# One order of steps per engine, tile 0 right behind projection unit 8, and three more buffers, in a decoder layer of attention and RWKV-7

## What was changed

Each engine now has its own list: a head, a pattern that is repeated for every tile, and a tail. Steps that did several things are split: `s{k}` on TensorE into `a{k}` (next GX) and `b{k}` (next E), `lab` into `lab` and `lak`, `rx`, `abk`, `exps`, `cum` and others into single instructions. Tile 0 follows unit 8, among units 9 to 19. `lora_a` goes to bank 4 (tile 0: bank 3) instead of 3. `ET` has two pairs of buffers; the squares of the keys go to `e1` instead of `k2`, the raw b to `rt` instead of `aa`, `rn_T` to `gs`, and units 9 to 13 use `z_own` instead of `z_tmp`.

```diff
-ITERATION = [
-    ("ln", 0), ("lab", 0), ("tr_k", 0), ("lakv", -1), ("kv0", -1), ("lora", 1), ("as0", -1),
-    ("s0", 0), ("ssq", 1), ("u0", -1), ("sig", 1), ("s1", 0), ("bu0", -1), ("cum", 1), ("rnT", 1), ("mid", 1),
-    ("s2", 0), ("as1", -1), ("kv1", -1), ("rx", 1), ("exps", 1), ("s3", 0), ("u1", -1), ("dpe", 1),
-    ("s4", 0), ("bu1", -1), ("abk", 1), ("own_rk", 1), ("tr_v", 1), ("s5", 0), ("tr_b", 1),
-    ("gs", 1), ("tanh", 2),
-]
+PE_HEAD = [
+    ("proj", 9), ("proj", 10), ("lora", 0), ("proj", 11), ("ssq", 0), ("proj", 12), ("proj", 13), ("rnT", 0),
+    ("proj", 14), ("rx", 0), ("proj", 15), ("tr_v", 0), ("proj", 16), ("proj", 17), ("proj", 18), ("lab", 0),
+    ("ln", 0), ("lora", 1), ("proj", 19), ("lak", 0), ("a0", 0), ("ssq", 1), ("b0", 0), ("tr_b", 0), ("lakv", 0),
+    ("a1", 0), ("rnT", 1), ("b1", 0), ("rx", 1), ("a2", 0), ("b2", 0), ("tr_k", 0), ("a3", 0), ("b3", 0), ("tr_v", 1),
+    ("b4", 0),
+]
+PE_TILE = [
+    ("a4", 0), ("as0", 0), ("tr_b", 1), ("a5", 0), ("kv0", 0), ("lab", 1), ("u0", 0), ("ln", 1), ("lak", 1),
+    ("lora", 2), ("a0", 1), ("b0", 1), ("bu0", 0), ("ssq", 2), ("a1", 1), ("b1", 1), ("tr_k", 1), ("kv1", 0),
+    ("as1", 0), ("a2", 1), ("rnT", 2), ("b2", 1), ("rx", 2), ("u1", 0), ("a3", 1), ("b3", 1), ("lakv", 1), ("bu1", 0),
+    ("tr_v", 2), ("b4", 1),
+]
+PE_TILES = 6
+DVE_TILE = [
+    ("kt", 1), ("E0", 1), ("G0", 1), ("Lak", 1), ("aa0", 2), ("xw0", 2), ("ET0", 1), ("st0", 0), ("xw2", 2),
+    ("ssm", 2), ("ET1", 1), ("cs", 2), ("dm", 2), ("ET2", 1), ("kk", 2), ("t2", 2), ("ET3", 1), ("st1", 0),
+    ("ET4", 1), ("at", 2), ("k2", 2),
+]
+ACT_TILE = [
+    ("tw", 3), ("ksq", 2), ("LX0", 1), ("xw1", 2), ("aa1", 2), ("LX1", 1), ("Ktok", 1), ("R1", 0), ("rnTe", 2),
+    ("LX2", 1), ("e2", 2), ("U1", 0), ("LX3", 1), ("dpe", 2), ("pe", 2), ("Vtok", 2), ("LX4", 1), ("R0", 1),
+    ("TT", 1), ("Btok", 2), ("U0", 1), ("pm", 2),
+]
+POOL_TILE = [
+    ("dp", 1), ("kka", 1), ("bt", 1), ("pca", 1), ("kx", 2), ("Sd0", 0), ("pcb", 1), ("rn", 2), ("Sd1", 0),
+    ("aa2", 2),
+]
...
-    "lora": [("lora_w", 7), ("lora_a", 3)], "ssq": [("ss", 7)], "rnT": [("rnT", 7)], "rx": [("rx", 7)],
+    "lora": [("lora_w", 7), ("lora_a", 4)], "ssq": [("ss", 7)], "rnT": [("rnT", 7)], "rx": [("rx", 7)],
-    "ln": [("ln0", 2), ("ln1", 3)], "lab": [("lab0", 0), ("lab1", 1)],
+    "ln": [("ln0", 2), ("ln1", 3)], "lab": [("lab0", 0), ("lab1", 1)], "lak": [("lak0", 0), ("lak1", 1)],
...
-        ET = [r(f"ET{i}", square) for i in range(2)]
+        ET = [[r(f"ET{b}{i}", square) for i in range(2)] for b in range(2)]
...
+        k_sq, b_raw = e1, rt
...
-            for n in range(N_SHIFT):
+            for n in range(N_ALL):
                 low_half(n + AHEAD)
...
             def lab(t):
+                need("bt", t + 1)
+                need("at", t + 1)
                 for g in range(2):
                     wait_bank(pe, f"lab{g}", t)
-                for a, c, g, cols in blocks():
-                    product(squares(bank(f"lab{g}"))[seat(g, c), a, :], halves(bt, g)[:, a, rows(c)],
-                            halves(at[t % 2], g)[:, a, rows(c)])
-                need("kt", t + 1)
                 o = [None, None]
                 for a, c, g, cols in blocks():
-                    o[g] = product(upper_squares(bank(f"lab{g}"))[rows(c), a, :], halves(kt, g)[:, a, rows(c)],
+                    o[g] = product(squares(bank(f"lab{g}"))[seat(g, c), a, :], halves(bt, g)[:, a, rows(c)],
                                    halves(at[t % 2], g)[:, a, rows(c)])
...
+            def lak(t):
+
+                need("kt", t + 1)
+                need("at", t + 1)
+                for g in range(2):
+                    wait_bank(pe, f"lak{g}", t)
```

More of the change, by code:

```diff
@@ L91 @@
-ITERATION_LAST = [
[5 rows of a table removed]
-]
-TAIL = [
[5 rows of a table removed]
-]
[L105 to L112, removed]
+PE_HEAD = [
[4 more added lines that the diff above has]
+    ("b4", 0),
+]
@@ new lines @@
+PE_TILE = [
[4 rows of a table added]
+]
+PE_TILES = 6
+PE_TAIL = [
[7 rows of a table added]
+]
+DVE_HEAD = [
[6 rows of a table added]
+]
+DVE_TILE = [
[3 more added lines that the diff above has]
+]
+DVE_TILES = 6
+DVE_TAIL = [
[5 rows of a table added]
+]
+ACT_HEAD = [
[5 rows of a table added]
+]
+ACT_TILE = [
[3 rows of a table added]
+]
+ACT_TILES = 5
+ACT_TAIL = [
[6 rows of a table added]
+    ("outT", 7),
+]
+POOL_HEAD = [
+    ("lo", 11), ("lo", 12), ("kx", 0), ("lo", 13), ("rn", 0), ("lo", 14), ("lo", 15), ("dp", 0), ("lo", 16),
+    ("aa2", 0), ("lo", 17), ("lo", 18), ("kka", 0), ("bt", 0), ("pca", 0), ("lo", 19), ("kx", 1), ("rn", 1),
+    ("pcb", 0), ("aa2", 1), ("zero", 0),
+]
@@ new lines, with in_order @@
+POOL_TILE = [
+    ("dp", 1), ("kka", 1), ("bt", 1), ("pca", 1), ("kx", 2), ("Sd0", 0), ("pcb", 1), ("rn", 2), ("Sd1", 0),
+    ("aa2", 2),
+]
+POOL_TILES = 6
+POOL_TAIL = [
+    ("dp", 7), ("kka", 7), ("bt", 7), ("pca", 7), ("rt", 7), ("rk", 7), ("Sd0", 6), ("pcb", 7), ("bv", 7), ("Sd1", 6),
+    ("gg", 7), ("Sd0", 7), ("var", 7),
+]
+def in_order(head, tile_steps, tiles, tail):
+    return head + [(step, i + t) for i in range(tiles) for step, t in tile_steps] + tail
+PE_ORDER = in_order(PE_HEAD, PE_TILE, PE_TILES, PE_TAIL)
@@ L126, with made_by @@
 for _k in range(LEVELS):
-    MAKES[f"s{_k}"] = [(f"x{_g}_{_k}", 2 + _g) for _g in range(2)]
+    MAKES[f"a{_k}"] = [(f"x{_g}_{_k}", 2 + _g) for _g in range(2)]
     if _k < LEVELS - 1:
-        MAKES[f"s{_k}"] += [(f"e{_g}_{_k}", _g) for _g in range(2)]
-BANK = {name: b for makes in MAKES.values() for name, b in makes}
-BANK_USES = {b: [(name, t) for step, t in ORDER for name, to in MAKES.get(step, ()) if to == b] for b in range(8)}
+        MAKES[f"b{_k}"] = [(f"e{_g}_{_k}", _g) for _g in range(2)]
+FIRST_LORA = [("lora_w", 7), ("lora_a0", 3)]
+def made_by(step, t):
+    return FIRST_LORA if step == "lora" and t == 0 else MAKES.get(step, ())
+BANK = {name: b for makes in (*MAKES.values(), FIRST_LORA) for name, b in makes}
+BANK_USES = {b: [(name, t) for step, t in PE_ORDER for name, to in made_by(step, t) if to == b] for b in range(8)}
 USE = {use: i for uses in BANK_USES.values() for i, use in enumerate(uses)}
 READER = {
-    "lora_w": ("xw0", 1, 1), "lora_a": ("aa0", 1, 1), "ss": ("ssm", 1, 1), "rnT": ("rnT", 1, 1), "rx": ("kk", 1, 1),
+    "lora_w": ("xw0", 1, 1), "lora_a": ("aa0", 1, 1), "lora_a0": ("aa0", 1, 1), "ss": ("ssm", 1, 1), "rnT": ("rnT", 1, 1), "rx": ("kk", 1, 1),
     "tr_b": ("B_tok", 1, 1), "tr_k": ("K_tok", 1, 1), "tr_v": ("V_tok", 1, 1),
@@ L144 @@
     READER[f"ln{_g}"] = ("G0", 2, _g + 1)
-    READER[f"lab{_g}"] = ("LakT", 2, _g + 1)
+    READER[f"lab{_g}"] = ("E0", 2, _g + 1)
+    READER[f"lak{_g}"] = ("LakT", 2, _g + 1)
     READER[f"mrb{_g}"] = ("MrbT", 0, _g + 1)
@@ L280, in build @@
         LakT = [[r(f"LakT{b}{i}", square) for i in range(2)] for b in range(2)]
+        r.at -= 2 * KB4 // 4
+        z_own = [r(f"z_own{i}", [P, 2 * P]) for i in range(2)]
         r.at = LATE_AT + 14 * KB4
@@ L480, in wait_raw, with run @@
             eng.wait_ge(raw_in[slot_of(q)], 16 * (loads_before(q) + 1))
[L482 to L485, removed]
+        def run(order, steps):
+            for step, t in order:
+                steps[step](t)
         block_ = ctx.enter_context(nc.Block())
@@ L580, in _, with constant_parts @@
             split_unit(2)
-            for n in range(3, Q0 + AHEAD):
+            for n in range(3, N_ALL + AHEAD):
                 split_unit(n)
[L584 to L593, removed]
+            def constant_parts(_):
+                act.wait_ge(proj_full, units_done(N_ALL, 2))
                 act.wait_ge(masks_ok, 2)
@@ L619, in norm_T, with middle, end, grown @@
                 wait_full(act, "rnT", t)
+                if t:
+                    wait_full(act, "rx", t - 1)
                 A(rn_T, bank("rnT")[0:HEADS, 0:P]).then_inc(done["rnT"], 1)
-            def exps(t):
+            def middle(t):
                 b = t % 2
                 need("cs", t + 1)
-                need("pc", 2 * (t - 2) + 1)
+                need("pca", t - 1)
+                need("pcb", t - 1)
                 A(pm[b][:], per_chunk(cs[:])[:, :, CHUNK // 2 - 1], ACT.Exp, scale=-LOG_DECAY).then_inc(done["pm"], 1)
+            def end(t):
                 need("dm", t + 1)
-                need("pc", 2 * (t - 1) + 1)
-                A(pe_[b][:], per_chunk(dm[:])[:, :, CHUNK - 1], ACT.Exp, scale=-LOG_DECAY).then_inc(done["pe"], 1)
+                need("pca", t - 1)
+                need("pcb", t - 1)
+                A(pe_[t % 2][:], per_chunk(dm[:])[:, :, CHUNK - 1], ACT.Exp, scale=-LOG_DECAY).then_inc(done["pe"], 1)
+            def grown(t):
+                need("dm", t + 1)
                 need("bt", t)
@@ L672, in read_products @@
                         act.wait_ge(u_full, 2 * (t - 1))
+                    if t == 0 and k == 1:
+                        act.wait_ge(proj_full, units_done(N_IN, 2))
                     for g in range(2):
```

(156 more changed lines are left out.)

118 lines of the change are left out of this document (66 added, 52 removed), and 39 rows, old and new, of tables (ACT_HEAD, ACT_TAIL, DVE_HEAD, DVE_TAIL).

## The program it belongs to

```python
h = rms_norm(x, attn_norm_g)
z = h @ w_in                         # 1024 -> 2560 columns, 20 units of 128
attn_out = sliding_window_attention(q, ka, va, sinks)    # 8 heads, window 128
zs = zr + (zr_prev - zr) * mu        # token shift of the RWKV columns
w_log = -softplus(-(w0 + tanh(xw) @ w2)) - 0.5;  decay = exp(-exp(w_log))
a = sigmoid(a0 + xa @ a2);  kk = normalized(xk * k_k);  k = xk * (1 + (a-1)*k_a)
# for each token and each of 8 heads:
#   S = S*w + (S @ -kk) (kk*a)^T + v k^T ;  y = S r
y = group_norm(y) ... + bonus, * gate
x = x + concat([attn_out, y]) @ w_out
x = x + square(relu(rms_norm(x) @ w_up)) @ w_down
out = rms_norm(x, final_norm_g)
```

## Where the time went without the edit

| what | value |
|---|---|
| median of 3 runs (lowest, highest) | 495.55 us (490.92, 498.48) |
| profiled execution, its own time | 496.86 us |
| its span (slowest core; all cores 481.6 to 495.1) | 495.1 us |
| TensorE busy | 441.1 us, 89% |
| VectorE busy | 323.2 us, 65% |
| ScalarE busy | 238.3 us, 48% |
| GpSimd busy | 159.7 us, 32% |
| granted TensorE clock, mean of the slowest core | 0.954 |

### Profiler output for the unedited kernel

The page is one execution under the profiler, slowest core; times in us unless marked ns, Lnnn a source line. Parts: engine busy times, 40 slices in busy tenths (PEclk is TensorE's granted clock), DMA queues, the critical chain, the costliest instruction groups (busy, mean ns, idle before and its releaser), DMA issues. The chain is left out here.

```text
span 495.1 us, 15252 instructions; the slowest of 8 cores (481.6 to 495.1 us)
## 1 busy us (share of the span) xinstructions
PE 441.1 (89%) x6590; PEld 379.3 (77%) x6590; DVE 323.2 (65%) x501; ACT 238.3 (48%) x416; POOL 159.7 (32%) x181
## 2 busy tenths in 40 slices
PE   4999999999988798787888888799997799999994
PEld 4787888888987678686877777678885588888883
DVE  1966555546976456565657484845448789989993
ACT  3931110002451445463646464514824478888872
POOL 2838884214483333352526243602002000000000
PEclk9899999999999879999999999957998799999997
DMA  7987012111753500000000000100115699999901
GB/s 202 321 253 246 1 50 79 42 48 50 207 160 134 172 3 5 4 3 4 4 5 3 4 5 4 46 3 3 40 50 168 157 305 321 314 344 331 388 11 42
DMA packets 16050, 56.06 MB, mean 113 GB/s; under 512 B 2160, under 2 KB 2160, under 8 KB 15984
## 3 DMA queue, kind: packets, MB, share of 16 engines
q1 hardware_dynamic: 15984, 55.09, 35.1%
HBM read 54.56 MB, written 0.52 MB: 111 GB/s over the span
## 5 line engine op out<-in xcount | busy, mean ns | idle before, releaser
L1093 DVE TENSOR_TENSOR w_lo<-w_raw,w_hi 128x1024 fp32r<-128x1024 f32 x72 | 86.1, 1221 | 9.4 <-ACT w_hi L544 6.3
L544 ACT ACTIVATE w_hi<-w_raw 128x1024 fp32r<-128x1024 f32 x72 | 75.1, 1060 | 17.1 <-PE bank L1757 13.0
L544 ACT ACTIVATE GX<-bank 128x512 f32<-128x512 f32 (+1 forms) x80 | 39.9, 551 | 49.4 <-PE bank L1467 49.4
L827 POOL TENSOR_TENSOR wu_lo<-w_raw,wu_hi 128x512 fp32r<-128x512 f32 (+1 forms) x20 | 44.0, 2200 | 60.0 <-ACT wu_hi L544 59.9
L544 ACT ACTIVATE wu_hi<-w_raw 128x1024 fp32r<-128x1024 f32 x20 | 21.0, 1057 | 87.6 <-PE bank L1406 58.9
L1093 DVE TENSOR_TENSOR ET<-bank,level 128x256 f32<-128x256 f32 x80 | 30.1, 418 | 46.0 <-PE bank L1467 45.9
L1467 PE MATMUL bank<-GX,ET 64*64 64x128 f32 (+1 forms) x1024 | 35.3, 272 | 9.6 <-DVE ET L1093 6.1
L886 POOL TENSOR_TENSOR ss<-ss,neg_half 128x1 f32<-128x1 f32 (+1 forms) x3 | 2.8, 926 | 113.7 <-DVE ss L1362 93.7
L1467 PEld LDWEIGHTS bank<-GX,ET 64*64 64x64 f32 x1024 | 28.3, 140 | 13.4 <-ACT GX L544 10.4
L1406 PE MATMUL bank<-h_hi,wu_hi 128*128 128x512 f32 x112 | 34.9, 393 | 0.0
L1406 PE MATMUL bank<-h_hi,wu_lo 128*128 128x512 f32 x112 | 34.5, 389 | 0.0
(11 more groups left out here) (236 smaller groups left out, 1072.1 us busy)
## 6 DMA issues: line engine op xcount, KB each, us to landing
w_raw<-in_w_rest SPq DMA_DIRECT2D x72, 512.0 KB, 7.6
w_raw<-in_w_units SPq DMA_DIRECT2D x20, 512.0 KB, 10.2
xs<-in_x_t SPq DMA_DIRECT2D x8, 512.0 KB, 12.2
x<-in_x_own SPq DMA_DIRECT2D x1, 512.0 KB, 3.3
gf_s<-in_g_final SPq DMA_DIRECT2D x1, 512.0 KB, 5.4
out<-y_out SPq DMA_DIRECT2D x2, 256.0 KB, 2.2
w2a_s<-in_w2a SPq DMA_DIRECT2D x1, 256.0 KB, 15.9
g_s<-in_g SPq DMA_DIRECT2D x1, 256.0 KB, 15.9
```

The costliest lines, as they stand in the source:

```text
L544: return nc.scalar.activation(o, i, f, **kw)
L827: G.tensor_tensor(flat(wu_lo[n % UNIT_RING][:])[:, c], w_raw[n % RAW][:, c], flat(wu_hi[n % UNIT_RING][:])[:, c].bitcast(F32), ALU.subtrac ...
L1093: return V.tensor_tensor(o, a, b, op)
```

## Forecast, written ahead of the run

The prediction took TensorE and the waits between short groups as the bound; 19 us from the tiles, 3 us from the head and 0 us from own tile and output make 22 us off 495.6 us: 474 us, 8 in 10 between 462 and 487.

## On the chip

Change in run time: -4.9%.

The changed kernel takes 468.85 us (466.81 to 471.58, 4 runs) beside 494.02 us (490.92 to 498.48, 4 runs) for the kernel before on the same chip: a ratio of 0.951 with an interval of 0.943 to 0.960. It is faster by 24 us. The profiled execution took 468.26 us. Further down, a median and its range take in executions of the chip's slower state, some per cent longer, while each ratio is formed without them and to the kernel before on the same chip.

A forecast was written before the change was run, and what follows sets the result against it.

The forecast's parts named there:

- The steady tiles: Tiles in steady state: idle time falls, saving 2.7 us in each of some 7 tiles, 19 us.
- The tile before: Steady state before the change: 24.17 us between two issues of `kt`, TensorE busy 20.4 us, idle 3.8 us.
- 1.1 us of idle time: Steady tiles: TensorE's estimated idle time left per tile after the change, from 3.8 us before.
- such stops (5.8 us): TensorE's waits on nothing the profile names, 5.8 us, read as a sign of steps late in the common order.
- other work between a product and its use: Solve levels 0 to 3: steps such as `bu0`, `tr_k`, `rx` fill TensorE's waits; part of the 19 us.
- the wait for `aa`: Waits on the additions before `ET`, 5.2 us, read as lateness from the common order, not load.
- The buffers: Second pair of `ET` buffers, own squares and raw b loosen the preparation; no separate size given.
- The `lak` wait for `E0`: One new wait: `lak` takes banks 0 and 1 only when `E0` has been read; no size given.
- The own tile's order and the output stage: Own tile and output stage: left unchanged, 0 us.
- The head: Tile 0's preparation runs under units 9 to 17 instead of 14 to 17, saving 3 us.
- The rival: Fixed orders make engines hold each other at `lak`, `a5`, head's `ev`: 1.3 us lost per tile, 506 us; slower 0.05.

## Review

### Why the prediction was right in its total and wrong in its parts

It forecast 22 us less, 474 us, and 24 us less were measured (ratio 0.951, 468.85 us). The main cause of the measured gain is that TensorE, which runs the same 6590 products, stands idle for less time between them: from 100 us to the first up piece 39.7 us before and 21.1 us after, in the middle core. Of these 18.6 us some 10.5 lie in the head and the five tiles and 8 behind tile 6, and the prediction left the tail out. Each part of its sum is judged below.

*The steady tiles were to give 19 us (2.7 us in each of 7).* They gave 1.8 us each: five tiles went from 116.6 to 107.6 us. Two terms of that sum were too large. The tile before was read from one pair of issues as 24.17 us, where five tiles on 8 cores give 23.3 each; and 1.1 us of idle time was to be left per tile where 1.9 us are left (9.4 us in five). The orders and the bank together took away every named wait of these tiles, some 13 us in five. But stops in which TensorE waited for nothing that the profile names grew from 3.7 to 9.3 us. The prediction had counted such stops (5.8 us) among the signs of a late step, and so as something that new orders would remove.

*The mechanism in the tiles was to be other work between a product and its use.* In part. Without the move of `lora_a` from bank 3 to bank 4, all else new, the five tiles took 114.3 us and the kernel about 8 us more by the ratios (0.967 against 0.951). So of the 9.0 us in these tiles some 6.7 hang on that one move, and the new pattern in bank 3 gives 2.3. The prediction read the wait for `aa`, the addition that empties the bank of `lora_a`, 5.2 us in 6 waits of at most 1.0 us, and put it down to the common order. The new order alone does not remove it: `lora_a` was written to the bank that level 0 of the solve needed next, and VectorE's emptying of it (0.69 us) stood in the solve. With the bank put back that wait came back as 5.3 us in 6 waits, in the new order, which still has `lora` directly ahead of level 0; whether another place for `lora` would do as well was not tried. A smaller part of the 6.7 us, 1.3 us, is a wait of `lora` for bank 3 that the kernel before did not have and that the new order would bring. The move in turn needs the new orders, for in the old one `lora` would wait for a sum in bank 4 that its own engine finishes only later; so the move was not tried in the old order.

*The buffers were to loosen the solve and the preparation.* The second pair of `ET` does nothing that can be measured: with one pair the kernel took 465.9 us (ratio 0.944), no more than with two. Nor did buffers and split steps help by themselves: with them, but in the old common order, the kernel was 2% slower than before (1.019), with 126.8 us for the five tiles against 116.6. The `lak` wait for `E0` that the prediction named does exist there, 3.2 us in 6 waits; the new pattern, which puts `u0` and `ln` between `lab` and `lak`, shows none.

*The own tile's order and the output stage were to stay unchanged, 0 us.* This is the step that failed. From tile 6 to the first up piece the kernel went from 87.6 to 74.5 us, 13 of the 24 us, or about 12 when products that moved ahead of the mark are left out; that is more than the five tiles gave. The largest piece that was isolated is a matter of VectorE's list alone: before, four weight pieces of 1.2 us stood among the steps that finish `yc`, and TensorE stood still for 2.9 us ahead of the transposes. Putting those pieces back into the changed kernel, with `var` and `split_b` a place or two later, lengthened the stretch from the first output piece to the first up piece from 17.6 to 22.7 us, more than the 4.5 us that the change had gained there (22.05 us before). That is shown in this stretch on all 8 cores and not in the total: the kernel took 469.5 us, no more than the changed one, while its five tiles ran 2.2 us shorter (105.4 us) in this execution on another chip; a kernel with one `ET` pair, timed on that chip too, took 465.9 us. Only 3 us of it is the wait; behind it the products ran at the lower clock (1.16 and 1.02 us in place of 0.73 and 0.62 for a pair). The remaining 9 us, ahead of the first output piece (65.9 to 56.9 us), come in this way: idle time falls from 7.2 to 1.3 us, some 1.5 us are the products that moved, and the clock of some cores is nearer to full. How they divide between the orders of the single engines was not tried.

*The head was to give 3 us.* It gave 2.0 us between the marks (82.5 to 80.55 us from 100 us to tile 1's `lak`) with some 66 more products in it, so about 3.5 us for the same work, as forecast. With the old head and all else new the kernel's ratio was 0.954 beside 0.951.

So the total came out near because an overestimate of the tiles and head (22 against some 14: 3.5 in the head, 9.0 in five tiles, 1.5 from tile 6 to 7) and an omission in the tail (0 against some 10) cancelled. That is luck. The rival, new orders whose engines hold each other up at `lak` and `a5`, did not come about in the changed kernel; a wait of this kind, at `lak`, showed in the kernel in the old order with split steps.

### What to carry to other kernels

Where a wait is booked on an addition that empties a PSUM bank, ask first which product wants that bank next: here, in the new order, moving one output to another bank was worth about 8 us, and a second buffer for the factors nothing. Go through the order of each engine in the last stage as closely as in the loop; a few long steps of no urgency among the steps that close a chain cost their own length and then a slower clock behind the stop. Measure a gain between the same events on all cores, and count the work between them, since a total can come out right from terms that are wrong.

### What the runs showed of the hardware

The granted clock fell behind a stop of 3 us. In the stretch from the first output piece to the first up piece it was 0.85 before (a stop of 2.9 us), 0.99 after (no such stop) and 0.85 again with VectorE's tail put back (3.0 us); a pair of 512-column products took 0.62 us at the 2.4 GHz level and 1.05 us or so at the 1.2 GHz level. The Trainium skill, "TensorE: Matmul & The Clock Gate", Part 1, says that a hardware block gates the clock by how busy TensorE has lately been; the three traces agree. The length of a stop alone does not settle it here: one stretch later in the changed kernel, the first pair of products behind a stop of 2.40 us took 1.22 us on core 1, and behind a stop of 2.42 us 0.74 us on core 5.

Steady tiles keep stops that no wait explains, and in the middle of runs of equal products. Core 0 of the changed kernel, TensorE:

```profile
219.01 0.50 PE L1583 MATMUL bank<-GX,ET 64*64 64x64 f32 x18 [0.98 <-issue]
...
223.84 0.51 PE L1840 MATMUL bank<-R_s,TT 64*64 64x64 f32 x11 [1.50 <-issue]
...
240.65 0.52 PE L1583 MATMUL bank<-ET,GX 64*64 64x64 f32 x20 [0.73 <-issue]
```

On core 0 they add up to 12.6 us on the solve's line between 105 and 355 us, where it was 5.8 us before: they surface as the named waits go. The traces tie them to the loading of instructions, in time. The trace of either kernel has 53 transfers of 16.4 KB on the instruction queue (0.87 MB). In the five steady tiles of the changed kernel the 8 cores have 212 of them, about 4 us apart, and 104 stops without a named wait. Each of the 104 stops begins 0.9 to 2.5 us behind the start of such a transfer, no two behind the same one, and together they last 76 us, 9.3 us in the middle core. Before, 51 of 56 such stops lie as close. That TensorE then waits for its instructions is likely but not shown, since no run changed their number or place; half of the transfers have no stop behind them. The Trainium skill, "Runtime: NRT & Kernel Launch", section "Instruction fetch mechanics", says that the instructions stream in by blocks of 16 KiB and that crossing a block is mostly hidden. The size of the transfers agrees; if the stops are such crossings, they are not hidden in this stretch.
